# Gate and up projections of four feed-forward stages as seven block products for eight, with the down products spread between the pairs of tiles

**Trace summary.** One profiled execution on the slowest core, in us unless ns is written; L12 is line 12 of the kernel. 1 busy time (PEld: TensorE's weight loads), 2 busy tenths in 40 slices (PEclk: granted clock), 3 DMA queues, 4 the chain that ended last, 5 costly groups with the idle time before them and its releaser, 6 DMA issues. The chain is left out here.

```text
span 4052.3 us, 76771 instructions
## 1 busy us (share of the span) xinstructions
PE 3794.8 (94%) x32494; PEld 3138.7 (77%) x32494; DVE 1373.0 (34%) x2758; ACT 1249.8 (31%) x2182; POOL 1260.1 (31%) x658
## 2 busy tenths in 40 slices
PE   6998999999899999989799999989999989989997
PEld 5877788888777677768698888768888868667785
DVE  3345211111444211175557775251111150643111
ACT  3234311121346322232234443231112142643222
POOL 2201222222334343332233432122222223634442
PEclk8999999999999999999879999999999989999998
DMA  4232232332200434332201100133233112012221
GB/s 175 69 107 100 89 124 89 111 107 83 74 5 32 160 136 166 135 108 107 82 21 30 28 22 24 63 120 110 77 114 130 52 52 74 23 48 86 96 85 71
DMA packets 118121, 342.82 MB, mean 85 GB/s; under 512 B 33103, under 2 KB 39759, under 8 KB 117455
## 3 DMA queue, kind: packets, MB, share of 16 engines
q1 hardware_dynamic: 117839, 338.73, 24.1%
HBM read 323.88 MB, written 16.93 MB: 84 GB/s over the span
## 5 line engine op out<-in xcount | busy, mean ns | idle before, releaser
L204 POOL TENSOR_TENSOR feed_low<-ring,feed_high 128x1024 fp32r<-128x1024 f32 (+1 forms) x236 | 620.5, 2629 | 1324.1 <-ACT feed_high L197 1292.1
L221 PE MATMUL ps<-hn_high,feed_high 128*128 128x512 f32 x2016 | 717.7, 356 | 9.3 <-DVE h L1231 5.1
L221 PE MATMUL ps<-hn_low,feed_high 128*128 128x512 f32 x2016 | 714.4, 354 | 0.0
L221 PE MATMUL ps<-hn_high,feed_low 128*128 128x512 f32 x2016 | 713.2, 354 | 0.0
L221 PEld LDWEIGHTS ps<-hn_high,feed_high 128*128 128x128 f32 x2016 | 381.1, 189 | 91.2 <-issue 24.6
L221 PEld LDWEIGHTS ps<-hn_high,feed_low 128*128 128x128 f32 x2016 | 381.0, 189 | 53.4
L221 PEld LDWEIGHTS ps<-hn_low,feed_high 128*128 128x128 f32 x2016 | 381.2, 189 | 51.4
L1400 DVE TENSOR_TENSOR ps<-feed_gate,ps 128x768 f32<-128x768 f32 (+1 forms) x88 | 73.0, 829 | 969.2 <-PE ps L221 949.2
L197 ACT ACTIVATE feed_high<-ring 128x1024 fp32r<-128x1024 f32 (+1 forms) x240 | 272.7, 1138 | 365.8 <-PE ps L221 365.7
L221 PE MATMUL ps<-feed_hid_high,feed_high 128*128 128x512 f32 (+1 forms) x1056 | 379.7, 360 | 0.0
L221 PE MATMUL ps<-feed_hid_high,feed_low 128*128 128x512 f32 (+1 forms) x1056 | 376.7, 357 | 0.0
(11 more groups left out here) (592 smaller groups left out, 7429.3 us busy)
## 6 DMA issues: line engine op xcount, KB each, us to landing
feed_side_ring<-in_ada SPq DMA_DIRECT2D x144, 512.0 KB, 5.7
ring<-in_ffn_g SPq DMA_DIRECT2D x88, 512.0 KB, 3.5
ring<-in_ffn_u SPq DMA_DIRECT2D x88, 512.0 KB, 3.5
ring<-in_ffn_d SPq DMA_DIRECT2D x64, 704.0 KB, 4.1
diff_side_ring<-in_ada SPq DMA_DIRECT2D x32, 512.0 KB, 4.2
ring<-in_od_in SPq DMA_DIRECT2D x24, 512.0 KB, 3.4
ring<-in_ev_in SPq DMA_DIRECT2D x23, 512.0 KB, 4.3
ring<-in_even_in SPq DMA_DIRECT2D x20, 512.0 KB, 3.8
```

The source lines that it names most:

```text
L204: pool.tensor_tensor(self.low[:, j % self.slots, 0:w], feed.ring[:, slot, 0:w], self.high[:, j % self.slots, 0:w].bitcast(F32), ALU.subtra ...
L221: mm = pe.matmul(dst, weights[a], values[b], start=first and n == 0, stop=last and n == 2)
```

**Timings so far.**

- time, median of 3 runs: 4054.96 us (4053.62 to 4080.22)
- profiled execution, its own time: 4054.95 us
- span of the profile: 4052.3 us
- TensorE matmul busy: 3794.8 us (94%)
- VectorE, ScalarE, GpSimd busy: 34%, 31%, 31%
- DMA, mean over the span: 85 GB/s
- mean granted TensorE clock: 0.951

**Task.**

```python
def swiglu(h, w_in, w_out):                 # layers 0 and 1
    g, u = jnp.split(h @ w_in, 2, axis=-1)
    return (jax.nn.silu(g) * u) @ w_out

def swiglu_2(h, w1, w3, w2):                # layers 2 and 3
    return (jax.nn.silu(h @ w1) * (h @ w3)) @ w2

h = h + g2 * swiglu(modulate(h, norm2_g[l], sh2, sc2), ffn_w_in[l], ffn_w_out[l])
...
x = layer_norm(ALPHA * x + g_f * swiglu_2(h, ffn_w1[i], ffn_w3[i], ffn_w2[i]), ln_g[i, 1], ln_b[i, 1])
```

**Modification.** The rows of a gate tile and an up tile, the two halves of the 1024 input features and the two halves of the tokens make a 2x2 by 2x2 block product. It is now computed with seven block products of 128x512 weights (`a11`, `a12`, `a22` and four sums `s1` to `s4`) with half of the tokens each, instead of eight. VectorE forms the sums of weights once per pair of tiles, forms the sums of activations (`cross`) at the start of the stage, and adds the seven results up from four PSUM banks. ScalarE and GpSimd split the seven operands and the down operands through six slots of 128x512. The weight ring has five slots of 1024 columns. Hidden chunks are used two at a time (a phase): the 8 output tiles of a phase are taken in halves, one half behind each pair of gate and up tiles, into units of half the tokens (768) or all of them (512), through three PSUM banks. A down tile is loaded as 128x1024 for two phases. The first part of the stage multiplies two pairs' `a11` and `a12` while the activations are prepared.

```diff
+RING_SLOTS = 5
+RING_FLOATS = 5632
...
     def ffn(g, u, d):
-        return [part for h in range(2) for part in (
-            ("feed_up_first", 1, [(0, g, 0, HALF * h), (1, u, 0, HALF * h)]),
-            ("feed_up", HALF // 2, [((2 + 2 * p + m) % 4, w, 2, HALF * h + 1 + p) for p in range(2) for m, w in enumerate((g, u))]),
-            ("feed_down", 2, [(s, d, 4, KC * h + s) for s in range(4)]))]
+        down = d.rearrange("(h n) p (c w) -> h c p n w", h=2, w=P)
+        source = {"g": lambda n: g[pair_chunk(n)], "u": lambda n: u[pair_chunk(n)],
+                  "d": lambda m: down[m % 2, m // 2]}
+        return ("feed", 1, [(j % RING_SLOTS, source[kind](n), None, 0) for j, (kind, n) in enumerate(FEED_TILES)])
...
+def pair_chunk(n):
+    return n // 2 + HALF * (n % 2)
+def operand_order():
+    order = [("a11", 0), ("a12", 0), ("a11", 1), ("a12", 1)]
+    for n in range(FC):
+        order += [("s2", n), ("s1", n), ("s3", n)]
+        if 1 <= n < FC - 1:
+            order += [("a11", n + 1), ("a12", n + 1)]
+        order += [("a22", n), ("s4", n)]
+        if n >= 2:
+            order += [("down", 2 * n - 4), ("down", 2 * n - 3)]
+    return order + [("down", 2 * FC - 4 + j) for j in range(4)]
+OPERANDS = operand_order()
+OPERAND_AT = {name: e for e, name in enumerate(OPERANDS)}
+PRODUCTS = [name for name in OPERANDS if name[0] != "down"]
+PRODUCT_AT = {name: p for p, name in enumerate(PRODUCTS)}
+def taking_order():
+    order = [("a12", 0), ("s2", 0), ("a12", 1), ("s1", 0), ("s3", 0), ("a22", 0), ("s4", 0)]
+    for n in range(1, FC):
+        order += [("s2", n), ("s1", n), ("s3", n)] + ([("a12", n + 1)] if n < FC - 1 else []) + [("a22", n), ("s4", n)]
+    return order
+TAKEN_AT = {name: e for e, name in enumerate(taking_order())}
+def feed_tiles():
+    tiles = []
+    for kind, n in OPERANDS:
+        tile = ("d", n // 4 * 2 + n % 2) if kind == "down" else ("g", n) if kind[0] == "a" and kind[1] == "1" else ("u", n)
+        if tile not in tiles:
+            tiles.append(tile)
+    return tiles
+FEED_TILES = feed_tiles()
+FEED_AT = {tile: j for j, tile in enumerate(FEED_TILES)}
...
+class CrossedStream(NormedStream):
...
+    def cross(self, dve, c):
+        h = self.half
+        t1, t2, t3 = (self.k.cross_raw[:, j, c, :] for j in range(3))
+        for a, b, s in self.second_half():
+            if s:
+                dve.scalar_tensor_tensor(out=t1[:, a - h:b - h], in0=self.raw(c, a, b), scalar=self.context_shifts[:, c:c + 1],
+                                         in1=self.raw(c, a - h, b - h), op0=ALU.add, op1=ALU.subtract)
+            else:
+                dve.tensor_tensor(t1[:, a - h:b - h], self.raw(c, a, b), self.raw(c, a - h, b - h), ALU.subtract)
+        for a, b, s in self.second_half():
+            dve.scalar_tensor_tensor(out=t3[:, a - h:b - h], in0=self.raw(c + 4, a, b), scalar=self.step_shifts[:, c, s:s + 1],
+                                     in1=self.raw(c, a, b), op0=ALU.add, op1=ALU.subtract)
+        dve.drain()
+        for a, b, s in self.second_half():
+            dve.scalar_tensor_tensor(out=t2[:, a - h:b - h], in0=self.raw(c + 4, a, b), scalar=self.shifts[:, c + 4, s:s + 1],
+                                     in1=t1[:, a - h:b - h], op0=ALU.add, op1=ALU.subtract)
+        dve.drain()
+        dve.scalar_tensor_tensor(out=self.raw(c, h, self.tokens), in0=self.raw(c + 4, 0, h), scalar=self.shifts[:, c + 4, 0:1],
+                                 in1=t2, op0=ALU.add, op1=ALU.subtract).then_inc(self.crossed, 1)
+    def apply(self, dve):
+        dve.drain()
+        dve.wait_ge(self.spread, 1)
+        for c in range(4):
+            self.scale(dve, c)
+            self.scale(dve, c + 4)
+            if c == 3:
+                if self.kept:
+                    dve.tensor_copy(self.kept_root, self.root).then_inc(self.root_read, 1)
+                else:
+                    dve.sem_inc(self.root_read, 1)
+            dve.drain()
+            self.cross(dve, c)
+            if c > 0:
+                self.low_pair(dve, c - 1)
+        dve.drain()
+        self.low_pair(dve, 3)
+        dve.drain()
...
+class Operands:
+    SLOTS = 6
...
+    def write_high(self, act, e):
+        if e >= len(OPERANDS):
+            return
+        name, n = OPERANDS[e]
+        if e >= self.SLOTS:
+            act.wait_ge(self.products, e - self.SLOTS + 1)
+        if name[0] == "s":
+            act.wait_ge(self.sums_ready, 4 * n + int(name[1]))
+        else:
+            self.wait_raw(act, name, n)
+        act.activation(self.high[:, e % self.SLOTS, :], self.source(name, n), ACT.Copy).then_inc(self.high_ready, 1)
+    def write_low(self, pool, e):
+        name, n = OPERANDS[e]
+        pool.wait_ge(self.high_ready, e + 1)
+        slot = e % self.SLOTS
+        pool.tensor_tensor(self.low[:, slot, :], self.source(name, n), self.high[:, slot, :].bitcast(F32), ALU.subtract).then_inc(self.low_ready, 1)
+        if name in ("a22", "s4") or name == "down" and n % 4 >= 2:
+            released = "a12" if name == "s4" else name
+            pool.drain()
+            pool.sem_inc(self.k.feed.used[self.k.feed.count(self.k.feed.at, self.tile(released, n))[0]], 1)
+    def add_three(self, dve, n):
+        self.wait_raw(dve, "a11", n)
+        self.wait_raw(dve, "a22", n)
+        if n:
+            dve.wait_ge(self.low_ready, OPERAND_AT["s3", n - 1] + 1)
+        a11 = self.raw("a11", n)
+        a22 = self.raw("a22", n)
+        slot = self.k.feed.count(self.k.feed.at, self.tile("a22", n))[0]
+        a21 = self.k.ring[:, slot, 0:512]
+        dve.tensor_tensor(self.sums[:, 0, :], a21, a22, ALU.add).then_inc(self.sums_ready, 1)
+        dve.drain()
+        dve.tensor_tensor(self.sums[:, 1, :], self.sums[:, 0, :], a11, ALU.subtract).then_inc(self.sums_ready, 1)
+        dve.tensor_tensor(self.sums[:, 2, :], a11, a21, ALU.subtract).then_inc(self.sums_ready, 1)
+        dve.drain()
+    def add_fourth(self, dve, n):
+        if n:
+            dve.wait_ge(self.low_ready, OPERAND_AT["s4", n - 1] + 1)
+        dve.tensor_tensor(self.sums[:, 3, :], self.raw("a12", n), self.sums[:, 1, :], ALU.subtract).then_inc(self.sums_ready, 1)
...
         @st.block.tensor
...
+            def product(name, n, values):
+                p = PRODUCT_AT[name, n]
+                if p >= 4:
+                    before, m = PRODUCTS[p - 4]
+                    if before == "a11":
+                        pe.wait_ge(s1_ready, m + 1)
+                    else:
+                        wait_taken(pe, before, m)
+                slot = operands.wait(pe, OPERAND_AT[name, n])
+                dst = bank(name, n)
+                for c in range(4):
+                    cols = slice(c * P, (c + 1) * P)
+                    high, low = operands.high[:, slot, cols], operands.low[:, slot, cols]
+                    vh, vl = norm.values(values, c)
+                    pe.matmul(dst, high, vh, start=c == 0, stop=False)
+                    pe.matmul(dst, high, vl, start=False, stop=False)
+                    mm = pe.matmul(dst, low, vh, start=False, stop=c == 3)
+                mm.then_inc(operands.products, 1)
...
+            norm.tensor(pe)
+            first_two()
+            for n in range(FC):
+                middle(n)
+                if next_c:
+                    sm.accumulate(pe, 4 + 2 * n)
+                if 1 <= n < FC - 1:
+                    first(n + 1)
+                last(n)
+                if next_c:
+                    sm.accumulate(pe, 5 + 2 * n)
+                if n >= 2:
+                    down(n // 2 - 1, half_units(n))
+            if next_c:
+                pe.wait_ge(sm.acc_read, sm.GROUPS)
+            down(PHASES - 1, range(PER))
 
...
         @st.block.vector
...
+            norm.vector(dve, ahead)
+            lower_left(0)
+            if next_c:
+                sm.take(dve, 0)
+            for n in range(FC):
+                first, second = slice(0, H), slice(H, tokens)
+                if n:
+                    put_low(n - 1)
+                if n + 1 < FC:
+                    operands.add_three(dve, n + 1)
+                operands.wait_product(dve, "s2", n)
+                dve.tensor_tensor(u2[:, :], s1[:, :], bank("s2", n), ALU.add).then_inc(taken, 1)
+                dve.drain()
+                if n == 0:
+                    lower_left(1)
+                operands.wait_product(dve, "s1", n)
+                dve.tensor_tensor(gate(n)[:, second], u2[:, :], bank("s1", n), ALU.add).then_inc(taken, 1)
+                dve.drain()
+                operands.wait_product(dve, "s3", n)
+                dve.tensor_tensor(upper[:, second], gate(n)[:, second], bank("s3", n), ALU.add)
+                dve.tensor_tensor(upper[:, first], u2[:, :], bank("s3", n), ALU.add).then_inc(taken, 1)
+                if 1 <= n < FC - 1:
+                    lower_left(n + 1)
+                if n + 1 < FC:
+                    operands.add_fourth(dve, n + 1)
+                dve.drain()
```

(182 more changed lines are left out.)

388 lines of the change are left out of this document (227 added, 161 removed).

**Estimate beforehand.** The prediction took TensorE to bound the feed-forward stages, with a new chain making it wait. It summed 4055 + 190 (pairs) - 17 (pairs without the chain) + 70 (starts) = 4298 us and predicted 4290 us, between 4180 and 4390 us.

**Effect.** New time over old: 1.1055, so slower.

The changed kernel takes 4495.18 us (median of 4 runs, 4492.41 to 4508.97) against 4067.59 us of the kernel before in the same call; the ratio is 1.1055, with a 95% interval of 1.0996 to 1.1115. It is slower, and the change is 1.8 times the forecast one: the predicted time was 4290 us with a range up to 4390 us.

The account below looks back on a forecast made before the run.

Parts of the forecast that it names:

- the net cost of a pair of tiles: Feed-forward pairs: each takes 4.4 us longer with 512 tokens and 0.6 us with 768, 190 us in all.
- the 17 us that the pairs without the chain were to give back: Feed-forward stages: the three pairs that have no chain take 17 us off the added time.
- The seven products are cheaper than the eight: TensorE's gate and up matmuls: 2.1 us less per pair with 768 tokens, 0.8 us with 512, 128 us over 88 pairs.
- A new chain of 11.0 us: Slot release 4.8, landing 3.5, sums and first addition 2.7 us; TensorE idles 5.2 us (512 tokens) or 2.2 us (768).
- With the up tile there before it is needed the products run unbroken, 3997 us: Rival, feed-forward pairs: up tile lands early, no waits, 4055 - 128 + 70 us; faster by over 1% got 0.08.
- A side tile no longer comes free: Feed-forward pairs: a side tile now costs TensorE time, included in the net cost without a size of its own.
- 15 to 20 us more at each start, 70 us in all: Stage starts: four crossing operations per chunk on VectorE and a GpSimd tail, with less TensorE work beside them.

**Why the prediction was right in its direction and too small in its size.**

**The main cause of the measured outcome is VectorE's order of work.** It makes the three sums of the next pair's weights ahead of the first addition of this pair (the one that adds up the `s2` product and frees its bank), and so TensorE waits for the PSUM bank of its first product until the next up tile has landed and been summed. With the sums moved behind the third addition, and nothing else, the kernel took 4156.5 us instead of 4495.2 us: 339 of 440 us (against the 4055 us of before in that call). TensorE's wait for the first addition went from 263.4 us to 18.3 us, and about 80 us that it had lost to the lower clock behind these waits went too.

The prediction had this chain, and its waiting time, right. **The step that failed is the net cost of a pair of tiles: the chain was priced as if TensorE went on at full speed behind each wait.** The clock had no term in the sum, and it cost about 80 us. Two further terms were too small: the side tiles and the start of a stage. The measured time is 197 us above the forecast sum of 4298 us: 110 us of that lie in the pairs and 73 us at the starts, and the 17 us that the pairs without the chain were to give back are nowhere seen by themselves.

- *The seven products are cheaper than the eight.* Right: 384 columns started 0.175 us apart where 0.174 us was interpolated, so 128 us less matmul time was a sound term. With order and side tiles mended a 768-token pair took 24.1 us against 26.4 us before.
- *A new chain of 11.0 us stands against 5.8 us of TensorE work in a 512-token pair.* Right, link by link, in a pair of layer 3: slot released after 4.6 us (4.8 us forecast), landing 3.4 us (3.5 us), sums and addition 2.6 us (2.7 us); TensorE waited 4.94 us where 5.2 us was forecast. In layer 1, which has side tiles, the waits were about 4 us. In the 768-token stages they were mostly about 2 us, forecast 2.2 us. In all TensorE waited 263 us, where 38 x 5.2 + 38 x 2.2 = 281 us was forecast.
- *With the up tile there before it is needed the products run unbroken, 3997 us.* Wrong. The chain was right, but the late tile was only one of the things behind which the first addition stood. With a sixth ring slot in the 512-token stages the tile was early and the kernel still took 4384.5 us: the sums then ran beside GpSimd at 1.6 to 1.8 us each instead of 0.7 us, behind a step that waited for ScalarE, and a pair took 20.5 us, where a pair without waits took 15.7 us. With the order changed nearly the whole wait went; the slot on top of that brought 7 us, no more than the spread of the runs.
- *The net cost of a pair: 4.4 us with 512 tokens, 0.6 us with 768.* This is the step that failed: measured 6.0 and 6.5 us, and 1.4 and 1.9 us. 19 pairs of each stage make 110 us of difference. The largest missing term is the clock. Behind a wait of 4.94 us the granted clock was 0.50 (1.0 is 2.4 GHz, 0.50 is 1.2 GHz), and 21 matmuls of 256 columns took 2.1 us more than at 0.12 us each. Over the last stage it was 0.87; without the waits it was 0.99. In the stage of layer 3, which has no side tiles, a pair of 23.1 us is 15.7 us of work (what it took with the order mended and a sixth slot), 5.1 us of waiting and 2.2 us lost to the lower clock. In layer 1 the clock costs 1.4 us per pair, and in layers 0 and 2 0.3 and 0.5 us.
- *A side tile no longer comes free.* Right, but too small. The sum holds about 0.5 us per pair for it with 768 tokens (2.2 us of waiting less 2.1 us of saved matmuls leave 0.1 us, and the net cost is 0.6 us). Before, four side tiles ran together and took 1.92 us; each alone takes 1.05 us, and a pair has two: 1.1 us more. The side matmuls went from 69.2 to 150.2 us of TensorE's time. Multiplying two together on top of the mended order gave 61 us back.
- *15 to 20 us more at each start, 70 us in all.* Mis-sized by half: the way to the second pair took 143 us longer in four stages. A run that left out the sums of activations took 60 us less than the changed kernel, so the crossing itself was sized about right; the rest, 83 us, was not foreseen and its cause stays open. The trace shows what the 143 us are made of on TensorE: over the four starts 98 us more idle time and, by estimate, 25 us more lost to the lower clock (0.72 instead of 0.86 in the first stage), with VectorE busy there for 64 us instead of 22 us.

With order and side tiles mended the kernel took 4095.4 us, still 1.0% above the kernel before. The pairs by then brought 102 us, and the starts still cost 139 us: what is left of the slowdown lies at the starts.

**What to carry to other kernels.**

VectorE took its instructions in the order of the program: in a pair of layer 3 the first addition ended 2.6 us after the late tile had landed, with three sums ahead of it. So put the instruction that frees a PSUM bank ahead of any preparation whose data may be late, and when a trace shows a wait for a DMA, ask first what stands behind it in that queue. In the two stages where both were tried the earlier tile took 3.3 and 2.6 us off a pair, and the new order 5.8 and 6.7 us. When TensorE is given a gap in every round, price the slow stretch behind the gap as well as the gap: with waits of about 5 us it added 2.2 us per round here, with waits of about 2 us 0.3 to 0.5 us. Before small matmuls are moved between large ones, look whether they shared the array with their neighbours.

**What the runs showed of the hardware that was not expected.**

- Waits of mostly about 2 us per pair left the granted clock at 0.99 and 0.98 (layers 0 and 2); waits of about 4 us (layer 1) brought it to 0.93 and of about 5 us (layer 3) to 0.87, with matmuls of 256 columns 0.21 us apart right behind the wait. It was 0.99 in the stage of layer 3 without the waits. The slow stretches cost TensorE 40 us in 18 pairs of layer 3.
- VectorE additions of two 512-column SBUF tensors took 0.69 us alone and 1.59 to 1.78 us beside GpSimd subtractions, and two of these took 1.48 and 1.49 us instead of 1.31 us. The sixth ring slot made the two meet; with five slots the late tile had kept them apart.
- 576 side matmuls of 128x32 weights took 150.2 us of TensorE's time with nearly all tiles alone, 82.5 us in groups of two and 69.2 us in groups of four, though each took 0.60 to 0.64 us.
